# First layer's experts with their tokens as the stationary operand

## The chip, the cores and the metric

One core of a Trainium2 chip runs the whole program. The metric is the time of one execution in device microseconds; of several runs the median counts.

## The reference

Two layers over 256 context tokens and 512 latent tokens of width 1024. Each layer has a mixer and then a mixture of experts in which every expert picks its tokens. The change concerns the experts of the first layer, where context and latent tokens are picked apart, 32 and 64 of them for each of 16 experts (in the second layer latent tokens alone):

```python
aff = softmax(h @ w_router)
vals, idx = lax.top_k(aff.T, cap)            # cap = 2 * tokens / 16 : 64 latent, 32 context
xs = h[idx]
hid = silu(xs @ w_e_gate[e]) * (xs @ w_e_up[e])     # 1024 -> 1408
ys = (hid @ w_e_down[e]) * vals                     # 1408 -> 1024
out = zeros.at[idx].add(ys)
```

All of it is in fp32. An expert's three matrices are 3 x 1408 x 1024 x 4 bytes, 17.3 MB, and are read once from HBM.

## The kernel before

Each engine has its own hand-written program; they meet in semaphores. The experts of a layer run one after the other, in a loop over 15 of them and a 16th written out (`expert`, L1003, inside PE's `moe`, L961). The weights pass through a ring of three slots of 16 KB a partition. An expert has nine pieces: gate and up in turn for columns 0 to 511, 512 to 1023 and 1024 to 1407 (2 MB, the last two 1.5 MB), then down in three pieces of 4, 4 and 3 blocks of 128 rows. SP's program issues them in this order (`piece`, L2382); before each it waits until PE has finished the piece that held the slot (`freed`, L2393).

In the first layer (`two` is false) the **weights are stationary** in gate and up: for every 128 columns and each of 8 row blocks, two products load 64 columns of the weight each and move the 96 tokens (64 latent, 32 context) through it (L1026). The halves go to partitions 0 to 63 and 64 to 127 of the same bank, so that the result has the hidden columns on the partitions and needs no turning:

```python
lo, c0 = 64 * half, f * P + 64 * half
ins = pe.matmul(b[lo:lo + 64, f * cap:(f + 1) * cap], w[:, k, c0:c0 + 64], e_xs[:, k, 0:cap], ...)
```

ScalarE takes silu of gate, VectorE multiplies by up into `e_hidT`, for each of the three column groups while PE is at the next. In the down product (L1053) the hidden values of 96 tokens are stationary and 512 columns of the down weight move, one product for each half of the output, in banks 6 and 7. ScalarE (L1138) and VectorE (L1592) evict a half each, times the token's weight, GpSimd adds the rows to HBM by an indirect DMA (L2265).

The next expert's tokens are chosen while the current one is computed: VectorE makes a selection matrix (`select`), PE turns it into row numbers (`choose`, L986, after the first two pieces), GpSimd gathers the rows (L2256), PE turns the rows (`turn_rows`, L999, before down) and VectorE scales them into `e_xs`.

The second layer has 64 tokens only, and there the **tokens are stationary** already: two products of 64 token columns, each with its own half of the weight columns moving (L1017, L1018), the hidden values turned by PE (`turn_hidden`, L1038) and copied by ScalarE, and a down product on two column halves. Elsewhere the conditioning's rows (`ada_rows`, L539) use four groups of 32 columns. L473 (`stir`) are products whose results nobody reads, L760 and L769 belong to the mixer, and L919 is the product with `w_out`, the last before the routing.

Of the kernel before, what the change touches and what calls it, by code (L numbers as in the profile page):

```python
# [19 lines left out]
ALU = mybir.AluOpType  # L20
AF = mybir.ActivationFunctionType
AX = mybir.AxisListType
P = 128

D = 1024
# [6 lines left out]
NE = 16  # L32
# [10 lines left out]
PIECES_EXP = 9  # L43
ADA_FIRST = 4
# [12 lines left out]
for _L in range(DEPTH):  # L57
    for _i, _name in enumerate(layer_pieces(_L)):
        PIECE[_L, _name] = N_IN[_L] + _i
    N_EXP.append(N_IN[_L] + len(layer_pieces(_L)))  # L60
    N_IN.append(N_EXP[_L] + PIECES_EXP * NE)
# [95 lines left out]
def hybrid_layers(nc, I, out, stop=None):  # L157
    ctx = ExitStack()
    with ctx:
# [31 lines left out]
        def pk(name):  # L191
# [7 lines left out]
                 "const_in", "pack_in", "x_in", "w_in0", "w_in1", "w_in2", "out_done", "x_new", "amod",  # L199
# [5 lines left out]
                 "rows_in", "rows_t", "xs", "gu", "silu", "hid", "hid_t", "hid_f", "ys", "ys_a", "ys_d", "scat", "put"] + [f"f_back{t}" for t in range(NT)]  # L205
# [25 lines left out]
        def run(n, cols):  # L231
            s = (n % SLOTS) * SLOT
            return ring[:, s:s + cols]
# [164 lines left out]
        e_sg = xr[:, 4 * T + FF:4 * T + FF + 1024].rearrange("p (b n) -> p b n", b=2)  # L398
        e_row = xr[:, 0:2048].rearrange("p (j n) -> p j n", j=2)
# [31 lines left out]
        s_sel = small[:, 504:506]  # L431
# [17 lines left out]
        def _(pe):  # L449
# [511 lines left out]
            def moe(L):  # L961
# [18 lines left out]
                n0 = N_EXP[L]  # L980

                def choose():

                    pe.wait_ge(sems["sel"], c.nth("sel"))
                    for t in QT:
                        ins = pe.matmul(banks[5][0:cap, 0:2], e_sel[:, t, 0:cap], e_ta[:, t, :], start=(t == QT[0]), stop=(t == QT[-1]))  # L986
                    if two:

                        for t in QT:
                            ins = pe.matmul(banks[5][64:64 + cap, 0:2], e_sel[:, t, 0:cap], e_ta[:, t, :],  # L990
                                            start=(t == QT[0]), stop=(t == QT[-1]))
                    ins.then_inc(sems["chosen"], 1)

                def turn_rows():
# [3 lines left out]
                    for k in range(KD):  # L998
                        ins = pe.transpose(banks[2 + k // 4][:, (k % 4) * cap:(k % 4 + 1) * cap], e_rows[0:cap, k * P:(k + 1) * P],  # L999
# [3 lines left out]
                def expert(e, last):  # L1003
# [4 lines left out]
                    def gate_up(g):  # L1008

                        for u in range(2):  # L1010
# [3 lines left out]
                            for k in range(KD if two else 0):  # L1014
# [5 lines left out]
                            for f in range(0 if two else n // P):  # L1020

                                b = banks[(0, 2, 0)[g] + u]
                                for k in range(KD):
                                    for half in range(2):
                                        lo, c0 = 64 * half, f * P + 64 * half
# [1530 lines left out]
```

## Time and profile before

| what | us |
|---|---|
| median of 3 runs | 3892.45 |
| lowest, highest | 3889.42, 3892.87 |
| profiled execution | 3899.97 |
| its span in the trace | 3898.2 |

The profile is of one execution. Its busy times are by engine: PE is TensorE's products, PEld its weight loads, DVE VectorE, ACT ScalarE, POOL GpSimd, SP the queue that issues DMAs. A product in fp32 appears as two records. Starts of records on PE are measured, and ends are modelled, so that one record's duration overlaps the next one's; the distance between starts is what PE spends. The two layers' expert stages lie at 1336 to 2153 us and 3182 to 3868 us of the span.

### The profile page before, as it was taken

Reading aid. Unit: us, or ns where it says so; the run is one execution under the profiler, and the core shown is the slowest. Engines: PE = TensorE matmul, PEld = TensorE weight load, DVE = VectorE, ACT = ScalarE, POOL = GpSimd, SP = SyncE. Lnnn points to the kernel's source line nnn. Section 1 sums busy time; section 2 is a strip of 40 time slices with the busy share of each in tenths; the row PEclk is TensorE's granted clock in tenths of the full one; section 3 lists DMA queues with packets and bytes.
Section 4 is the critical chain, followed back from the end, with each engine's and each line's share of the span. In section 5 each row is a group of like instructions: output and inputs, shape, how many; then the busy total and the mean of one; then the engine's idle time right before and its main releaser. Section 6 shows DMA issues by size and latency. Waiting matters only on the chain.

```text
span 3898.2 us, 63116 instructions
## 1 busy us (share of the span) xinstructions
PE 3598.3 (92%) x26404; PEld 2509.2 (64%) x26404; DVE 1096.8 (28%) x2418; ACT 698.3 (18%) x1332; POOL 129.9 (3%) x188
## 2 busy tenths in 40 slices
PE   7999999999999999999999999998989997888886
PEld 4565766767785877777777766756667664444443
DVE  1433323426612411111110453315264231111112
ACT  2322212012213100000000432221122211010101
POOL 0000100000000000000000000000000000000000
PEclk8999999999899999999999999898989999999998
DMA  5652010020112399999999302020201249999997
GB/s 202 248 209 73 22 54 22 12 76 28 45 37 81 137 346 356 356 355 358 355 353 352 140 3 73 22 76 11 73 31 49 76 179 410 409 410 413 413 412 314
DMA packets 100540, 739.73 MB, mean 190 GB/s; under 512 B 7968, under 2 KB 14240, under 8 KB 60464
## 3 DMA queue, kind: packets, MB, share of 16 engines
q1 hardware_dynamic: 88208, 692.67, 45.1%
q0 software_dynamic: 12192, 45.14, 4.0%
q8 instruction: 94, 1.54, 0.2%
q14 instruction: 46, 0.38, 0.0%
HBM read 712.57 MB, written 25.21 MB: 189 GB/s over the span
## 4 chain that ended last, share of the span: by engine, by line
PE 74%; DMA 16%; DVE 5%; ACT 3%; issue 1%; DVEq 0%; SPq 0%; POOL 0%; ACTq 0%; POOLq 0%
PE psum L568 13%; PE psum L1026 10%; PE psum L1053 10%; PE psum L496 7%; DMA ring<-in_w_e_gate 6%; DMA ring<-in_w_e_down 6%; PE psum L489 5%; DMA ring<-in_w_e_up 4%; PE psum L919 4%; PE psum L473 3%; PE psum L1017 3%; PE psum L570 3%; PE psum L683 3%; PE psum L701 2%; PE psum L503 2%; PE psum L788 2%
## 5 line engine op out<-in xcount | busy, mean ns | idle before, releaser
L568 PE MATMUL psum<-HT,ring 128*128 128x256 f32 x2560 | 623.9, 400 | 17.9 <-DVEq L1664 7.8
L568 PEld LDWEIGHTS psum<-HT,ring 128*128 128x128 f32 x2560 | 509.0, 202 | 121.1 <-issue 28.5
L1053 PE MATMUL psum<-ring,work 128*96 128x512 f32 (+1 forms) x1408 | 466.2, 595 | 23.5 <-DMA ring<-in_w_e_down 23.4
L1026 PE MATMUL psum<-work,ring 128*64 128x96 f32 x11264 | 475.4, 246 | 5.3 <-issue 3.6
L1026 PEld LDWEIGHTS psum<-work,ring 128*64 128x64 f32 x11264 | 466.6, 137 | 20.8 <-issue 17.5
L1017 PE MATMUL psum<-ring,work 128*64 128x256 f32 x1536 | 368.3, 396 | 100.9 <-DMA ring<-in_w_e_gate 71.0
L1017 PEld LDWEIGHTS psum<-ring,work 128*64 128x64 f32 x1536 | 210.9, 142 | 233.7 <-DMA ring<-in_w_e_gate 86.4
L1053 PEld LDWEIGHTS psum<-ring,work 128*96 128x96 f32 (+1 forms) x1408 | 166.4, 150 | 288.3 <-issue 254.7
L1018 PE MATMUL psum<-ring,work 128*64 128x256 f32 (+1 forms) x1536 | 349.3, 367 | 0.0
L496 PE MATMUL psum<-ring,HT 128*128 128x512 f32 (+1 forms) x768 | 276.0, 521 | 0.0
L1138 ACT ACTIVATE work<-psum,small 128x768 f32<-128x768 f32 (+3 forms) x176 | 131.0, 744 | 785.3 <-PE psum L1053 491.4
L496 PEld LDWEIGHTS psum<-ring,HT 128*128 128x128 f32 x768 | 145.8, 190 | 127.3 <-issue 120.5
L1141 ACT ACTIVATE work<-psum 128x512 f32<-128x512 f32 (+8 forms) x232 | 110.2, 475 | 630.1 <-PE psum L496 236.9
L489 PE MATMUL psum<-HT,ring 128*128 128x256 f32 (+5 forms) x688 | 216.4, 476 | 0.3 <-issue 0.3
L1018 PEld LDWEIGHTS psum<-ring,work 128*64 128x64 f32 x1536 | 193.2, 141 | 1.0
L1592 DVE TENSOR_SCALAR work<-psum,small 128x64 f32<-128x64 f32 (+3 forms) x122 | 52.9, 434 | 478.9 <-PE psum L1053 430.8
L1138 ACT ACTIVATE YT<-psum,pack 128x256 f32<-128x256 f32 x160 | 75.7, 473 | 614.2 <-PE psum L570 569.7
L489 PEld LDWEIGHTS psum<-HT,ring 128*128 128x128 f32 (+2 forms) x688 | 123.3, 181 | 90.6 <-issue 76.2
L1138 ACT ACTIVATE X<-psum 128x384 f32<-128x384 f32 (+3 forms) x112 | 43.3, 387 | 755.1 <-PE psum L1026 420.5
L570 PE MATMUL psum<-YT 128*128 128x256 f32 x640 | 164.2, 379 | 0.0
L473 PE MATMUL psum<-const 128*128 128x256 f32 x632 | 148.2, 393 | 0.0
L919 PE MATMUL psum<-ring,X 128*128 128x512 f32 x320 | 140.5, 598 | 4.1 <-DVEq L2034 2.1
(177 smaller groups left out, 3253.7 us busy)
## 6 DMA issues: line engine op xcount, KB each, us to landing
ring<-in_w_e_gate SPq DMA_DIRECT2D x64, 2048.0 KB, 9.6
ring<-in_w_e_up SPq DMA_DIRECT2D x64, 2048.0 KB, 12.3
ring<-in_w_e_down SPq DMA_DIRECT2D x64, 2048.0 KB, 9.9
ring<-in_w_ada SPq DMA_DIRECT2D x24, 2048.0 KB, 9.8
ring<-in_w_e_gate SPq DMA_DIRECT2D x32, 1536.0 KB
ring<-in_w_e_up SPq DMA_DIRECT2D x32, 1536.0 KB, 8.9
ring<-in_w_e_down SPq DMA_DIRECT2D x32, 1536.0 KB, 9.5
ring<-in_w_gate SPq DMA_DIRECT2D x16, 2048.0 KB, 9.0
```

Source lines behind the costliest of these rows:

```text
L473: pe.matmul(b[:, 0:256], ident, const[:, 0:256], start=True, stop=True)
L489: ins = pe.matmul(b[0:M, 0:n], w[:, k, c0:c0 + M], HT[:, k, off:off + n], start=(k == 0), stop=(k == KD - 1))
L496: ins = pe.matmul(b[:, 0:n], HT[:, k, t * P:(t + 1) * P], w[:, k, c0:c0 + n], start=(k == 0), stop=(k == KD - 1))
L568: pe.matmul(b[:, 0:256], w[:, k, d4 * P:(d4 + 1) * P], HT[:, k, off:off + 256], start=(k == 0), stop=(k == KD - 1))
L570: ins = pe.matmul(b[:, 256:512], wbr[:, m % 2, i, d4 * P:(d4 + 1) * P], YT[:, n_ % 2, i, off:off + 256], start=(i == 0), stop=(i == 1))
L683: ins = pe.matmul(b[:, m, at:at + ln], q(it, m), k(it, m, at, ln), start=True, stop=True)
L919: ins = pe.matmul(b[:, :], mT[:, k, t * P:(t + 1) * P], w[:, k, :], start=(k == 0), stop=(k == KD - 1))
L1017: pe.matmul(b[0:64, 0:256], e_xs[:, k, 0:64], w[:, k, 0:256], start=(k == 0), stop=(k == KD - 1))
L1018: ins = pe.matmul(b[64:128, 0:n - 256], e_xs[:, k, 0:64], w[:, k, 256:n], start=(k == 0), stop=(k == KD - 1))
L1026: ins = pe.matmul(b[lo:lo + 64, f * cap:(f + 1) * cap], w[:, k, c0:c0 + 64], e_xs[:, k, 0:cap], start=(k == 0), stop=(k == KD - 1))
L1053: ins = pe.matmul(banks[6 + half][lo:lo + cap, :], e_hidT[:, at, 0:cap], w[:, k, half * 512:half * 512 + 512], start=(f == 0), stop=(f == ...
L1138: c.seq(act.activation(*a, **kw))
```

## The change

In the first layer, tokens become the stationary operand. An expert has twelve pieces through four slots of 12 KB a partition: four of gate and four of up, each two blocks of 128 rows with all 1408 columns, then down in blocks of 3, 3, 3 and 2. For each row block PE makes four products with the 64 latent tokens stationary and 352 weight columns moving, on two halves of 64 columns, and four with the 32 context tokens stationary and 384 columns moving, on four groups of 32 columns. The four context groups overlap by 64 columns, so that all have 384. When up is complete, VectorE multiplies in three parts, PE turns the result in eight transposes of up to 128 columns, one of 64 and two small products with the identity for the upper halves, with the turning of the next expert's rows in between, and ScalarE copies three parts to SBUF. Down is split too: latent tokens on two halves with 512 output columns each (bank 6), context tokens on four groups with 256 each (bank 7). Evictions become three on each of ScalarE and VectorE. `choose` also makes 64- and 32-column groups, writes to bank 7, and stands after the first piece, behind a wait for the evictions of the expert before. The first four pieces of the stage wait for all three old slots; the first three weights of layer 1 wait for the last two down pieces. The weights of layer 0 are stored in the new order ahead of the launch. Layer 1 keeps its form.

```diff
+SUBS = 4
+SUB = SLOTS * SLOT // SUBS
+PIECES_K = 12
+GU = (8, 6)
+YS = (4, 3)
+FF_HALF = FF // 2
+DOWN_K = ((3, 9, 4), (10, 0, 6), (1, 7, 2), (8, 5))
+LAT_AT = {3: 0, 9: 64, 4: 128, 10: 192, 0: 256, 6: 320, 1: 384, 7: 448, 2: 512, 8: 576, 5: 640}
+CTX_AT = {3: 704, 0: 736, 9: 768, 6: 800, 4: 832, 1: 864, 10: 896, 7: 928, 5: 960, 2: 992, 8: 1056}
...
+        def sub(i, cols):
+            s = ((i + 2) % SUBS) * SUB
             return ring[:, s:s + cols]
...
+        k_hid = xr[:, 4 * T:4 * T + 2 * FF_HALF - 320]
+        k_sg = xr[:, 4 * T + 1088:4 * T + 2176]
+        k_hidT = area(14 * D + KD * CAPS, 1088)
+        k_cut = ((0, 0, 352), (1, 352, 704), (2, 704, 1088))
...
+                picked = banks[5][:, 0:4] if two else banks[7][:, 256:260]
+                turned = 2 if two else 3
...
+                    for t in range(CT, NT):
+                        for lo in (0, 64):
+                            ins = pe.matmul(picked[lo:lo + CAP_L, 0:2], e_sel[:, t, 0:CAP_L], e_ta[:, t, :],
+                                            start=(t == CT), stop=(t == NT - 1))
+                    for t in range(0 if two else CT):
+                        for q in range(4):
+                            ins = pe.matmul(picked[32 * q:32 * q + CAP_C, 2:4], e_sel[:, t, CAP_L:CAPS], e_ta[:, t, :],
+                                            start=(t == 0), stop=(t == CT - 1))
...
+                def expert_both(e, last):
+                    def wpiece(i):
+                        pe.wait_ge(sems[f"we_in{(i + 2) % SUBS}"], (e * 3 + (i // SUBS + 1)) * 16)
+
+                    def product(i, b):
+
+                        wpiece(i)
+                        w = sub(i, 2 * FF).rearrange("p (k n) -> p k n", k=2)
+                        for j in range(2):
+                            k = 2 * (i % 4) + j
+                            on = {"start": k == 0, "stop": k == KD - 1}
+                            for x, c0, c1 in k_cut[0:2]:
+                                for half in range(2):
+                                    lo = 64 * half
+                                    ins = pe.matmul(banks[b + x][lo:lo + CAP_L, 0:352], e_xs[:, k, 0:CAP_L],
+                                                    w[:, j, half * FF_HALF + c0:half * FF_HALF + c1], **on)
+                                if k == KD - 1 and b:
+                                    ins.then_inc(sems["up"], 1)
+                            for q in range(4):
+                                s = (q // 2) * FF_HALF + (q % 2) * 320
+                                ins = pe.matmul(banks[b + 2][32 * q:32 * q + CAP_C, 0:384], e_xs[:, k, CAP_L:CAPS],
+                                                w[:, j, s:s + 384], **on)
+                        ins.then_inc(sems["gu"], 1)
+
+                    def turn_hidden(between):
+
+                        def turn(b, at, hid, lo, hi, r0=0, r1=P):
+                            return pe.transpose(banks[b][0:hi - lo, at:at + r1 - r0], hid[r0:r1, lo:hi], ident[r0:r1, r0:r1])
+
+                        def turn_high(b, at, hid, lo, r0, r1):
+                            return pe.matmul(banks[b][64:128, at:at + r1 - r0], hid[r0:r1, lo:lo + 64], ident[r0:r1, r0:r1],
+                                             start=True, stop=True)
+
+                        lat, ctx_ = k_hid[:, 0:FF_HALF], k_hid[:, FF_HALF:FF_HALF + 384]
+                        pe.wait_ge(sems["hid"], c.nth("hid"))
+                        pe.nop(nofuse=True)
+                        turn(0, 0, lat, 0, 128)
+                        turn(0, 128, lat, 128, 256)
+                        pe.wait_ge(sems["hid"], c.nth("hid"))
+                        pe.nop(nofuse=True)
+                        turn(0, 256, lat, 320, 448)
+                        turn(0, 384, lat, 448, 576).then_inc(sems["hid_t"], 1)
+                        turn(1, 0, lat, 576, 704)
+                        turn(1, 128, lat, 256, 320, 0, 64)
+                        turn_high(1, 128, lat, 256, 64, P)
+                        between()
+                        pe.wait_ge(sems["hid"], c.nth("hid"))
+                        pe.nop(nofuse=True)
+                        turn(1, 192, ctx_, 0, 128)
+                        turn(1, 320, ctx_, 128, 256).then_inc(sems["hid_t"], 1)
+                        turn(2, 0, ctx_, 256, 384)
+                        turn_high(2, 0, ctx_, 256, 64, 96).then_inc(sems["hid_t"], 1)
+
+                    def down(i):
+
+                        wpiece(2 * KD // 2 + i)
+                        w = sub(2 * KD // 2 + i, len(DOWN_K[i]) * D).rearrange("p (k n) -> p k n", n=D)
+                        for j, f in enumerate(DOWN_K[i]):
+                            on = {"start": (i, j) == (0, 0), "stop": f == DOWN_K[-1][-1]}
+                            if (i, j) == (0, 0):
+                                pe.wait_ge(sems["hid_f"], c.nth("hid_f"))
+                            for half in range(2):
+                                lo = 64 * half
+                                pe.matmul(banks[6][lo:lo + CAP_L, :], k_hidT[:, LAT_AT[f]:LAT_AT[f] + CAP_L],
+                                          w[:, j, half * 512:half * 512 + 512], **on)
+                        if i == 0:
+                            pe.wait_ge(sems["hid_f"], c.nth("hid_f", 2))
+                        for j, f in enumerate(DOWN_K[i]):
+                            on = {"start": (i, j) == (0, 0), "stop": f == DOWN_K[-1][-1]}
+                            for q in range(4):
+                                ins = pe.matmul(banks[7][32 * q:32 * q + CAP_C, 0:256], k_hidT[:, CTX_AT[f]:CTX_AT[f] + CAP_C],
+                                                w[:, j, q * 256:q * 256 + 256], **on)
+                        ins.then_inc(sems["ys"], 1)
+
+                    pe.wait_ge(sems["xs"], c.nth("xs"))
+                    product(0, 0)
+                    pe.wait_ge(sems["ys_a"], c.nth("ys_a"))
+                    pe.wait_ge(sems["ys_d"], c.nth("ys_d"))
+                    if not last:
+                        choose()
+                    for i in range(1, 4):
+                        product(i, 0)
+                    for i in range(4, 8):
+                        product(i, 3)
+
+                    def next_rows():
+                        if not last:
+                            pe.wait_ge(sems["idx_next"], c.nth("idx_next"))
+                            turn_rows()
+
+                    turn_hidden(next_rows)
+                    for i in range(4):
+                        down(i)
 
                 choose()
                 stir_bank(banks[0], 14)
                 turn_rows()
                 stir_bank(banks[0], 5)
                 pe.wait_ge(sems["idx_next"], c.nth("idx_next"))
-                per = {"xs": 1, "sel": 1, "idx_next": 1, "rows_in": 16, "ys_a": 1, "ys_d": 1, "hid_f": 3} | ({"hid": 3} if two else {})
+                per = {"xs": 1, "sel": 1, "idx_next": 1, "rows_in": 16, "ys_a": 1, "ys_d": 1, "hid_f": 3, "hid": 3}
...
+                def hidden_both():
+
+                    act.wait_ge(sems["gu"], c.nth("gu", 4))
+                    for x, c0, c1 in k_cut:
+                        do(k_sg[:, c0:c1], banks[x][:, 0:c1 - c0], AF.Silu)
+                        act.sem_inc(sems["silu"], 1)
+                    c.nth("gu", 4)
+                    for x, c0, c1 in ((0, 0, 512), (1, 512, 960), (2, 960, 1088)):
+                        act.wait_ge(sems["hid_t"], c.nth("hid_t"))
+                        copy(k_hidT[:, c0:c1], banks[x][:, 0:c1 - c0])
+                        act.sem_inc(sems["hid_f"], 1)
...
+                    act.wait_ge(sems["ys"], c.nth("ys", YS[L]))
+                    do(e_ys[0:CAP_L, 0:512], banks[6][0:CAP_L, :], AF.Copy, scale=s_sel[0:CAP_L, 1, 0:1])
+                    for q in range(2 if cap != 64 else 0):
+                        do(e_ys[CAP_L:CAPS, 256 * q:256 * q + 256], banks[7][32 * q:32 * q + CAP_C, 0:256], AF.Copy,
+                           scale=s_sel[32 * q:32 * q + CAP_C, 1, 1:2])
...
+                def hidden_both():
+                    for x, c0, c1 in k_cut:
+                        dve.wait_ge(sems["silu"], c.nth("silu"))
+                        if x < 2:
+                            dve.wait_ge(sems["up"], c.nth("up"))
+                        else:
+                            dve.wait_ge(sems["gu"], c.nth("gu", 8))
+                        tt(k_hid[:, c0:c1], k_sg[:, c0:c1], banks[3 + x][:, 0:c1 - c0], ALU.mult)
                         dve.sem_inc(sems["hid"], 1)
...
+                    dve.wait_ge(sems["ys"], c.nth("ys", YS[L]))
+                    ts(e_ys[0:CAP_L, 512:1024], banks[7 if cap == 64 else 6][64:64 + CAP_L, :], s_sel[64:64 + CAP_L, 1, 0:1], ALU.mult)
+                    for q in range(2, 4 if cap != 64 else 2):
+                        ts(e_ys[CAP_L:CAPS, 256 * q:256 * q + 256], banks[7][32 * q:32 * q + CAP_C, 0:256],
+                           s_sel[32 * q:32 * q + CAP_C, 1, 1:2], ALU.mult)
...
-                if n >= SLOTS:
+                if L and n < N_IN[L] + SLOTS:
+                    sp.wait_ge(sems["ys"], YS[0] * NE - (2 if n == N_IN[L] else 0))
+                elif n >= SLOTS:
...
+                def piece_both(e, i):
+                    if i < 8:
+                        cols, s = 2 * FF, (i % 4) * 2 * FF * P
+                        src = I[("w_e_gate", "w_e_up")[i // 4]]
+                    else:
+                        cols, s = len(DOWN_K[i - 8]) * D, 3 * (i - 8) * D * P
+                        src = I["w_e_down"]
+                    sp.dma_start(sub(i, cols), src[L, e, s:s + cols * P].rearrange("(p x) -> p x", p=P)
+                                 ).then_inc(sems[f"we_in{(i + 2) % SUBS}"], 16)
...
+                if L == 0:
+                    for i in range(SLOTS):
                         need(sp, n0 + i - SLOTS)
...
+                    for i in range(PIECES_K):
+                        if i >= SUBS:
+                            freed_both(0, i)
+                        piece_both(0, i)
+                        if i == SUBS - 1:
+                            sp.wait_ge(sems["aff"], L + 1)
+                            sp.dma_start(packs[:, :], I["pack"][L + 1]).then_inc(sems["pack_in"], 16)
```

## Rows read from the trace of the kernel before

**Rows 1.** The page: the span, and busy time, share and records of PE.
```profile
span 3898.2 us, 63116 instructions
...
PE 3598.3 (92%) x26404; PEld 2509.2 (64%) x26404; DVE 1096.8 (28%) x2418; ACT 698.3 (18%) x1332; POOL 129.9 (3%) x188
```

**Rows 2.** Windows: both expert stages (busy by engine in page order; clock, DMA share, GB/s).
```profile
1336.00:2152.60 816.60, 806.69 (x12268) 606.70 (x12268) 99.11 (x275) 51.76 (x78) 35.73 (x30) 1.00 0.93 350
...
3181.68:3831.00 649.32, 537.37 (x4015) 301.16 (x4016) 76.32 (x224) 65.63 (x135) 35.05 (x30) 0.97 1.00 408
```

**Rows 3.** Timeline of PE (start, us; [idle before]): an expert of layer 0.
```profile
1440.22 10.78 PE L1026 MATMUL psum<-work,ring 128*64 128x96 f32 x256
1450.93 1.18 PE L986 MATMUL psum<-X 128*96 128x2 f32 x12
1452.04 18.70 PE L1026 MATMUL psum<-work,ring 128*64 128x96 f32 x448
1470.67 0.88 PE L999 MATMUL psum<-const,X 96*128 96x96 f32 x8
1471.39 19.05 PE L1053 MATMUL psum<-ring,work 128*96 128x512 f32 x44
1490.37 1.87 PE L1026 MATMUL psum<-work,ring 128*64 128x96 f32 x40
```

**Rows 4.** Waits of PE, 1336 to 2153 (us in total, times, longest).
```profile
PE psum L1053 <- DMA ring<-in_w_e_down: 5.3, 6, 1.4
PE psum L1026 <- issue: 3.6, 4, 1.7
```

**Rows 5.** Timeline of PE: four 32-column groups, then 128 columns.
```profile
142.30 1.93 PE L539 MATMUL psum<-ring,small 128*32 128x512 f32 x16
144.16 1.05 PE L548 MATMUL psum<-const,work 128*128 128x2 f32 x8
```

**Rows 6.** Timeline of PE, layer 1: pairs of 64 columns, then the choice.
```profile
3313.04 0.38 PE L1017 MATMUL psum<-ring,work 128*64 128x256 f32 x1
...
3317.36 0.38 PE L1017 MATMUL psum<-ring,work 128*64 128x256 f32 x1
3317.36 0.38 PE L1018 MATMUL psum<-ring,work 128*64 128x256 f32 x1
3317.57 0.40 PE L986 MATMUL psum<-X 128*64 128x2 f32 x5
...
3317.98 0.43 PE L990 MATMUL psum<-X 128*64 128x2 f32 x5
```

**Rows 7.** Timeline of PE, layer 1: turning, rows, first piece of down.
```profile
3337.68 0.44 PE L1038 MATMUL psum<-const,X 128*128 128x128 f32 x2
3338.05 0.71 PE L999 MATMUL psum<-const,X 64*128 64x64 f32 x8
3339.07 3.65 PE L1053 MATMUL psum<-ring,work 128*64 128x512 f32 x16 [0.31 <-DMA ring<-in_w_e_down]
3342.66 0.53 PE L1038 MATMUL psum<-const,X 128*128 128x128 f32 x2
```

**Rows 8.** Timeline of PE: from 8 rows to 64 rows.
```profile
374.36 1.50 PE L760 MATMUL psum<-const,work 8*128 8x8 f32 x22
375.78 1.57 PE L769 MATMUL psum<-work 64*128 64x512 f32 x4
```

**Rows 9.** Groups by line and form, 1336 to 2180.
```profile
L1588 DVE TENSOR_TENSOR work<-X,psum 128x384 f32<-128x384 f32 x32 | 17.7, 554 | 269.7 <-PE psum L1026 269.7
...
L1592 DVE TENSOR_SCALAR work<-psum,small 96x512 f32<-96x512 f32 x16 | 12.0, 747 | 268.7 <-PE psum L1053 268.7
...
L1141 ACT ACTIVATE X<-psum 128x512 f32<-128x512 f32 x4 | 2.4, 597 | 8.0 <-PE psum L958 8.0
```

**Rows 10.** Timeline of PE: the end of w_out's product, and layer 1's first product.
```profile
1264.48 3.60 PE L919 MATMUL psum<-ring,X 128*128 128x512 f32 x8
...
2195.09 7.07 PE L489 MATMUL psum<-HT,ring 128*128 128x256 f32 x32
```

More of the change, by code:

```diff
@@ L1013, in gate_up @@
                             w = slot(n0 + 2 * g + u, n)
-                            for k in range(KD if two else 0):
+                            for k in range(KD):
                                 b = banks[(0, 2, 0)[g] + u]
@@ L1019, in gate_up @@
                                                 start=(k == 0), stop=(k == KD - 1))
[L1020 to L1025, printed above, removed]
-                                        ins = pe.matmul(b[lo:lo + 64, f * cap:(f + 1) * cap], w[:, k, c0:c0 + 64], e_xs[:, k, 0:cap],
-                                                        start=(k == 0), stop=(k == KD - 1))
                             ins.then_inc(sems["gu"], 1)
@@ L1034, in turn_hidden @@
                         b = banks[(4, 5, 4)[g]]
-                        for j in range(2 if two else 0):
+                        for j in range(2):
                             rows = P if 4 * g + 2 + j < NF else 64
@@ L2121, in now_chosen @@
                     copy(idx[0:cap, 1:2], idx[0:cap, 0:1])
-                    copy(s_sel[0:both, 1:2], s_sel[0:both, 0:1])
+                    copy(s_sel[:, 1, 0:1 + (cap != 64)], s_sel[:, 0, 0:1 + (cap != 64)])
                     dve.sem_inc(sems["idx_now"], 1)
@@ L2327, in need @@
             else:
[L2329 to L2332 removed]
+                raise KeyError(n)
         @block.sync
@@ L2398, in freed @@
                     if i < 6:
[L2399 removed]
+                        sp.wait_ge(sems["gu"], e * 6 + (L * NE * GU[0] + i + 1))
                     else:
[L2401 to L2412 removed]
@@ L2530, in row_pieces, with row_pairs, row_triples @@
                            for r in range(0, f, 512)], -1)
+def row_pairs(w):
+    E, d, f = w.shape
+    at = lambda a, b: list(range(a * P, b * P))
+    cols = (at(3, 5) + at(5, 6)[:64] + at(0, 3) + at(9, 11) + at(5, 6)[64:] + at(6, 9))
+    return w[:, :, cols].reshape(E, d // (2 * P), 2, P, f).transpose(0, 1, 3, 2, 4).reshape(E, -1)
+def row_triples(w):
+    E, f, d = w.shape
+    rows = w.reshape(E, NF, P, d)
+    return np.concatenate([rows[:, list(of)].transpose(0, 2, 1, 3).reshape(E, -1) for of in DOWN_K], -1)
 def kernel(**inputs):
```

147 lines of the change are left out of this document (70 added, 77 removed).

## Prediction

> **What bounds the kernel now.** I read the windows first, then one expert on PE, PE's waits, and last the places where TensorE goes from one operand size to another. PE is busy 92% of the span [rows 1]. In the first layer's expert stage, 816.6 us for 16 experts or 51.0 us each, it is busy 807 us at granted clock 1.00, the upper of its two levels (2.4 GHz), while DMA moves 350 GB/s; in the second layer's stage PE is busy 83% and DMA moves 408 GB/s without a pause, 649.3 us for 15 experts or 43.3 us each [rows 2]. So the stage that changes is bound by PE, and DMA could go 17% faster. One expert from 1440.22 to 1490.37 takes 50.15 us with no gap: gate and up 10.71 and 18.63, choice of the next tokens 1.11, turning their rows 0.72, down 18.98 [rows 3]. Over the stage PE waits 5.3 us for the down pieces and 3.6 us for "issue" [rows 4]; over half of the 14.2 us by which 816.6 exceeds 16 x 50.15. The question is thus what PE needs for an expert in the new form, and whether anything new stops it.
>
> **Prices of a pass.** A product in fp32 leaves two records, called passes here. A pass of 512 columns takes 18.98/44 = 0.43 us [rows 3]; one of 256 columns 4.32/20 = 0.216 us, on both 64-column halves at once, since L1017 and L1018 start together [rows 6]. Both are 0.84 ns a column, so 352 columns cost 0.297 us and 384 cost 0.324. Do four 32-column groups run at once? The kernel has one such line: 16 records of 512 columns follow each other on four groups in 144.16-142.30 = 1.86 us [rows 5], against 4 x 0.429 = 1.716 for full fourfold overlap and 3.4 for twofold. They do.
>
> **What a change of size costs.** The same row has 0.144 us more than its four passes. Eight passes of 512 on 64-column halves followed by 128-column transposes take 3342.66-3339.07 = 3.59 us instead of 3.43, 0.158 more [rows 7]. The gate and up records fit both 128 passes in 10.71 us and 224 in 18.63 only with 0.0825 us a pass and 0.15 us for each stretch [rows 3]. Where the line changes but the size stays 64 (L1018 to L986, 3317.36 to 3317.57) there is one pass between the starts and nothing more [rows 6]. So each uninterrupted stretch of one size costs about 0.15 us beyond its passes: the array empties, and the next weights aren't loaded ahead. No row has 64 next to 32 columns. Bounds: nothing, as between equal sizes [rows 6], or 0.158 [rows 7]. The nearest case, between two sizes that are both less than full, is L760 (8 rows) to L769 (64 rows): 22 records in 1.42 us, at 0.061 each 0.07 more [rows 8], where little was in flight. I take 0.15.
> The Trainium skill, TensorEngine Tiling (Array Packing), Key Properties, says that changing the tiling mode, not just the tile, drains TensorE; by it 64 to 32 columns is such a change and the sum below holds, and without a drain it would be 6 us an expert lower.
>
> **The change, an expert at a time.**
> - Gate and up. Each of 8 row blocks, twice: latent tokens, 2 x 2 passes of 352 columns on two halves, 1.19 us, plus 0.15; context tokens, 2 passes of 384 on four groups, 0.65, plus 0.144. That is 2.13 us, x16 = 34.1. The passes alone are 29.4, the 29.3 of today with its two stretches: the form gains nothing here and pays 32 stretches.
> - Down. Latent 11 x 2 x 0.429 = 9.44 (both halves of the output at once), context 11 x 2 x 0.216 = 4.75, 8 stretches 1.2: 15.4 against 18.98. The gain, 3.6 us, is here.
> - Choice. 16 records on 64 columns (about 0.65 us by the same form in layer 1, L986 and L990, [rows 6]) and 16 on 32 columns, 0.1 to 0.3, two stretches: 1.1. It moves behind the first piece and now waits there for the evictions, as its result lies in bank 7. Everything on PE is queued behind it; the first piece, 4.3 us, covers DVE's 0.75 [rows 9] plus two quarter evictions and the selection after them, about 3 us.
> - Turning. Eight transposes of 128 columns at 0.11 ((3338.05-3337.68-0.15)/2, [rows 7]), the rows 0.72, two small products of 64 columns, four stretches: 2.4 us where 0.72 stood. The multiplies (0.55, [rows 9]) of the first two thirds fall under the last context pass, the third and the copies to SBUF (0.60 for 512 columns) under the turning of rows and the first down passes, so I put nothing for the seam.
> Sum: 34.1 + 15.4 + 1.1 + 2.4 = 53.0, against 50.15 undisturbed.
> - DMA. 17.3 MB an expert in 53 us is 326 GB/s, below the 350 of now; the four smaller slots wait for PE as the three do. I put 0.2 us of waits for today's 0.9, bounds 0 and 0.9. The period is 53.2 against 51.0, +2.2 us, x16 = +35. The loop body has far fewer instructions (8 products a row block where 22 stood), so most of the 3.6 us of "issue" goes: -3.
> - Ends. All four slots wait for the last use of w_out, near 1268, and 6.3 MB at 408 GB/s are 15 us, done long before 1336 [rows 2, 10]; the pack load waits behind them with the same cover. Two of layer 1's first three loads now wait for the very last down product; their layer's first product is at 2195 and the stage ends near 2153 [rows 2, 10]. Extra evictions after the last down product lie open: +1.
> Together +33 us. The profiled execution took 3899.97 us, span 3898.2 and 1.8 around it, 7.5 above the median 3892.45; the difference is carried over to the median: **3925 us**.
>
> **Rivals.**
> - *No drain between 64 and 32 columns* (faster). Place: the 40 stretches in products and down; price 0.15 each, 6 us. PE would need 47.0, still over DMA's 43.3; with 0.9 of waits 47.9, 16 x 3.1 = 50 us less, 3842. The turning point is 0.09 us a stretch, where 47.0 + 0.2 + 40 x 0.09 is today's 51. For it: no row has this pair. Against it: every other change of size shown costs about 0.15.
> - *The price is near that point* (no change), by smaller drains on fewer columns or a gain that I miss: 3885 to 3900. Rows 8 give 0.07, but the last record there has 8 columns.
> - *The seam opens* (slower still). Today gate, up and multiply are pipelined in three groups; now all of the hidden values come at the end of up. If three multiplies and the first copy stand bare, 1.6 + 0.6 + 0.5 of signals = 2.7 us, x16 = 43 more, 3967. Against it: the orders above leave each about half a microsecond.
> - *Four groups overlap only in twos* (much slower). The context passes, 16 x 0.65 + 4.75 = 15.1 us an expert, would double: x16 = 242 more, near 4165. The 1.86 us for 16 records speak against it, since twofold overlap would take 3.4 [rows 5]. The Trainium skill, TensorE: Matmul & The Clock Gate, Measured speedup vs the span model, has 2.38 for three column tiles, 0.79 of full. Scaled so, the context passes would take 19.1 us, an estimate, and the time would be near 3989; the trace, with 1.716 of 1.86 us in full overlap, is closer to full and decides.
>
> **How the numbers follow.** Forecast 0.76, no drain 0.10, near the turning point 0.07, seam 0.05, overlap in twos 0.02. A measurement can tell about 0.2% of this kernel, 8 us. Within the forecast 0.7 to 1.0 us around 53 gives 3910 to 3940. The range reaches down to no change and up towards the opened seam: 3887 to 3952, leaving out the drain-free case and the far end of the seam. Faster 0.12, same 0.09, slower 0.79.
>
> **What would show it.** In the changed profile a k step (latent to latent) takes 2.1 us if the drain is there, 1.83 if not; a stretch of 352 columns and one of 384 alternate; a down piece of three blocks takes 4.2 us or 3.9; the stage takes near 850 us, at granted clock 1.00, DMA near 335 GB/s. A stage below 816 us, or PE waiting for DVE or ACT at the turning by over 0.5 us an expert, would prove the forecast wrong.

## The result, and the profile of the changed kernel

The changed kernel is **slower**, by half a percent: median 3913.18 us (3910.66 to 3920.2, 5 runs) against 3892.45 of the kernel before in the same session (3886.57 to 3899.44, 5 runs). The ratio is 1.0055, with an interval of 1.0037 to 1.0072; that is 14 to 28 us, and the difference of the medians is 20.7. The profiled execution took 3911.94 us, its span is 3910.2.

The page of the changed kernel: PE is as busy as before, with a fifth fewer records (against [rows 1]).

```profile
span 3910.2 us, 53154 instructions
...
PE 3619.9 (93%) x21172; PEld 2182.6 (56%) x21172; DVE 1116.0 (29%) x2466; ACT 737.0 (19%) x1412; POOL 130.3 (3%) x188
```

Windows of the changed kernel, over the first layer's stage with the wait that ends it, over its first expert, and over 650 us of the second layer's stage; the columns are those of [rows 2].

```profile
1329.10:2171.60 842.50, 839.45 (x7016) 290.67 (x7016) 119.77 (x327) 90.46 (x159) 36.03 (x31) 1.00 0.91 339
1329.10:1381.65 52.55, 52.55 (x441) 18.26 (x442) 5.92 (x18) 2.84 (x6) 0.95 (x1) 1.00 0.80 287
3195.00:3845.00 650.00, 537.18 (x4027) 298.99 (x4028) 76.41 (x225) 66.12 (x136) 35.11 (x30) 0.97 1.00 409
```

PE is busy 839.45 us in the stage, at granted clock 1.00, and it is busy without a gap: in the first expert 52.55 of 52.55 us. The second layer's stage is as it was. One expert on PE in the timeline of the changed kernel (start, us, line and form; compare [rows 3]):

```profile
1329.10 1.40 PE L1103 MATMUL psum<-ring,work 128*64 128x352 f32 x8 [0.77 <-DVEq L2253]
...
1333.33 0.63 PE L1006 MATMUL psum<-X 128*64 128x2 f32 x16
1333.89 0.31 PE L1010 MATMUL psum<-X 128*32 128x2 f32 x16
1334.13 1.40 PE L1103 MATMUL psum<-ring,work 128*64 128x352 f32 x8
1335.46 0.85 PE L1109 MATMUL psum<-ring,work 128*32 128x384 f32 x8
1336.24 1.40 PE L1103 MATMUL psum<-ring,work 128*64 128x352 f32 x8
...
1363.76 0.99 PE L1116 MATMUL psum<-const,X 128*128 128x128 f32 x6
...
1366.08 0.30 PE L1119 MATMUL psum<-const,X 32*64 32x32 f32 x2
1366.31 2.79 PE L1152 MATMUL psum<-ring,work 128*64 128x512 f32 x12
1369.03 1.50 PE L1159 MATMUL psum<-ring,work 128*32 128x256 f32 x24
1370.46 2.79 PE L1152 MATMUL psum<-ring,work 128*64 128x512 f32 x12
...
1381.65 1.40 PE L1103 MATMUL psum<-ring,work 128*64 128x352 f32 x8
```

Read it by distances between starts. A k step is what PE does for one row block of gate or of up: a latent stretch (L1103) and a context stretch (L1109). Choice 0.80 (1333.33 to 1334.13), gate and up 33.86 (the rest of 1329.10 to 1363.76, 16 k steps of 2.116), turning 2.55 (to 1366.31), down 15.34 (to 1381.65): 52.55 us. Every one of the 15 experts of the loop takes this time, and the written-out one, without choice and rows, takes 51.15 (2117.41 to 2168.55). 15 x 52.55 + 51.15 = 839.4, so the stage holds no stall. PE's waits in the stage of the changed kernel say the same:

```profile
PE psum L975 <- DVEq L1758: 5.1, 1, 5.1
PE psum L1103 <- DVEq L2253: 0.8, 1, 0.8
```

The first belongs to the mixer behind the stage (about 4.1 us before), the second to the very first expert. No row names DMA or "issue", where [rows 4] had both.

**Where the time went.** From the first product to the last one's end the stage takes 839.5 us (1329.10 to 2173.70 - 5.15), by the same measure 816.7 before: +22.7. An expert costs 2.40 more (x15 = 36.0), the last one 2.8 more (51.15 against 50.15 - 1.83 without choice and rows). The stage before was 16.1 us longer than such undisturbed experts, 9.9 of them with PE idle, and of these 16.1 nothing is left: 36.0 + 2.8 - 16.1 = +22.7. Outside, the profiled execution gave 6.9 us back ahead of the stage, 2.3 between the stages and 1.9 in the second one, and lost 0.5 after it, hence only +12.0 between the two spans. The 6.9 us lie where the change touches nothing, and in other kernels of this study, all unchanged there, the stage began between 1328 and 1335 us (1336 before); the medians, 20.7 apart, are nearer to the stage.

### The profile page after: what moved, and what is told of

Its sections match the earlier page's. It is cut to its first block, busy times and chain, and to the rows that moved or that the text cites. A ratio compares the mean times of both kernels' runs of the same rounds, so it can differ in the third digit from the quotient of the medians.

```text
span 3910.2 us, 53154 instructions
## 1 busy us (share of the span) xinstructions
PE 3619.9 (93%) x21172; PEld 2182.6 (56%) x21172; DVE 1116.0 (29%) x2466; ACT 737.0 (19%) x1412; POOL 130.3 (3%) x188
## 4 chain that ended last, share of the span: by engine, by line
PE 78%; DMA 13%; DVE 5%; ACT 3%; issue 1%; DVEq 0%; SPq 0%; POOL 0%; ACTq 0%; POOLq 0%
PE psum L585 13%; PE psum L1103 9%; PE psum L513 7%; DMA ring<-in_w_e_gate 5%; PE psum L506 5%; PE psum L1109 5%; PE psum L1152 4%; DMA ring<-in_w_e_down 4%; PE psum L936 4%; PE psum L1037 3%; PE psum L490 3%; PE psum L587 3%; PE psum L700 3%; PE psum L718 2%; DMA ring<-in_w_e_up 2%; PE psum L1159 2%
## 5 line engine op out<-in xcount | busy, mean ns | idle before, releaser
L1103 PE MATMUL psum<-ring,work 128*64 128x352 f32 x2048 | 359.4, 472 | 0.8 <-DVEq L2253 0.8
L1037 PEld LDWEIGHTS psum<-ring,work 128*64 128x64 f32 x1536 | 212.7, 143 | 233.2 <-DMA ring<-in_w_e_gate 86.6
L1240 ACT ACTIVATE work<-psum 128x512 f32<-128x512 f32 (+9 forms) x280 | 133.1, 475 | 898.5 <-PE psum L1116 269.1
L1237 ACT ACTIVATE work<-psum,small 128x768 f32<-128x768 f32 (+3 forms) x208 | 146.0, 702 | 640.9 <-DVEq L1825 251.1
L1700 DVE TENSOR_TENSOR X<-X,psum 128x352 f32<-128x352 f32 (+3 forms) x112 | 48.1, 430 | 744.2 <-PE psum L1038 417.7
L1103 PEld LDWEIGHTS psum<-ring,work 128*64 128x64 f32 x2048 | 124.2, 136 | 226.2 <-issue 225.6
L1109 PE MATMUL psum<-ring,work 128*32 128x384 f32 x2048 | 218.3, 498 | 0.0
L1038 PEld LDWEIGHTS psum<-ring,work 128*64 128x64 f32 x1536 | 194.9, 142 | 0.0
L1704 DVE TENSOR_SCALAR work<-psum,small 128x64 f32<-128x64 f32 (+2 forms) x154 | 68.6, 446 | 426.1 <-PE psum L1159 214.7
L1064 PE MATMUL psum<-ring,work 128*64 128x512 f32 x704 | 160.8, 598 | 19.8 <-DMA ring<-in_w_e_down 19.8
L1152 PE MATMUL psum<-ring,work 128*64 128x512 f32 x704 | 165.2, 601 | 0.0
L1237 ACT ACTIVATE X<-psum 128x352 f32<-128x352 f32 (+3 forms) x112 | 43.8, 391 | 613.4 <-PE psum L1038 333.4
```

Of the source, the lines that this page charges most:

```text
L1037: pe.matmul(b[0:64, 0:256], e_xs[:, k, 0:64], w[:, k, 0:256], start=(k == 0), stop=(k == KD - 1))
L1038: ins = pe.matmul(b[64:128, 0:n - 256], e_xs[:, k, 0:64], w[:, k, 256:n], start=(k == 0), stop=(k == KD - 1))
L1064: ins = pe.matmul(banks[6 + half][lo:lo + CAP_L, :], e_hidT[:, at, 0:CAP_L], w[:, k, half * 512:half * 512 + 512], start=(f == 0), stop=(f ...
L1103: ins = pe.matmul(banks[b + x][lo:lo + CAP_L, 0:352], e_xs[:, k, 0:CAP_L], w[:, j, half * FF_HALF + c0:half * FF_HALF + c1], **on)
L1109: ins = pe.matmul(banks[b + 2][32 * q:32 * q + CAP_C, 0:384], e_xs[:, k, CAP_L:CAPS], w[:, j, s:s + 384], **on)
L1152: pe.matmul(banks[6][lo:lo + CAP_L, :], k_hidT[:, LAT_AT[f]:LAT_AT[f] + CAP_L], w[:, j, half * 512:half * 512 + 512], **on)
```

## The experiments

Theory: PE is the bound, the new form pays about 0.145 us for every stretch of one operand size, and the gain in down doesn't make up for 32 such stretches in gate and up plus the longer turning. Rivals: the context products don't overlap fully; or the new order of pieces and the evictions hold PE. Counts of product records are the timeline's, each with a weight load beside it; in the expectations they are 8 higher, the eight transposes of rows being taken twice.

**1. The same products, grouped by piece** (`e1_by_piece`): latent products of both row blocks first, then context.

```diff
                                 if k == KD - 1 and b:
                                     ins.then_inc(sems["up"], 1)
+                        for j in range(2):
+                            k = 2 * (i % 4) + j
+                            on = {"start": k == 0, "stop": k == KD - 1}
                             for q in range(4):
```

> In each piece of gate and up, both row blocks' latent products come first and both context products after them: 16 stretches fewer an expert, the same passes. Theory (each change between 64- and 32-column groups costs about 0.14 us): the piece goes from 4.24 to 3.95 us, an expert from 52.55 to 50.3, 36 us less in all, near 3877, under the kernel before. Rival (the context passes themselves overlap less than fully, or the new banks and weights cost the time): the piece stays at 4.24 and the time near 3913.

Measured: 3876.24 us (7 runs; before 3891.07), ratio 0.9966 (0.9954 to 0.9977). An expert takes 50.19 us. PE's timeline of this kernel:

```profile
1388.13 2.59 PE L1103 MATMUL psum<-ring,work 128*64 128x352 f32 x16
1390.65 1.50 PE L1112 MATMUL psum<-ring,work 128*32 128x384 f32 x16
1392.08 2.59 PE L1103 MATMUL psum<-ring,work 128*64 128x352 f32 x16
```

A piece takes 3.95 us where two k steps took 4.23. Sixteen stretches fewer saved 52.55 - 50.19 = 2.36 us, **0.148 each**, with every product kept. That alone turns the slower kernel into a faster one.

**2. No change of size in gate and up** (`e2_same_size`): context on two groups of 64 columns; half of its gate and up columns are left out.

```diff
-                            for q in range(4):
-                                s = (q // 2) * FF_HALF + (q % 2) * 320
-                                ins = pe.matmul(banks[b + 2][32 * q:32 * q + CAP_C, 0:384], e_xs[:, k, CAP_L:CAPS],
+                            for q in range(2):
+                                s = q * FF_HALF
+                                ins = pe.matmul(banks[b + 2][64 * q:64 * q + 64, 0:384], e_xs[:, k, CAP_C:CAPS],
```

> The four context products on 32-column groups become two on 64-column groups with the same 384 columns moving (32 latent tokens more as weights), so half of the context's gate and up columns are left out; the number of passes in time and the banks stay. Theory: no change of size is left in gate and up, a row block takes 1.84 us instead of 2.12, an expert 48.1, 72 us less than 3913. Rival (the extra 0.29 us of a row block comes from other weights or another bank): it stays at 2.12. A second rival, that at 48 us an expert the weights are late: PE then waits for DMA in the products.

One run: 3860.71 us, 20 over the time expected, though the step is the one expected. PE's timeline:

```profile
1440.35 1.35 PE L1103 MATMUL psum<-ring,work 128*64 128x352 f32 x8
1441.53 0.81 PE L1109 MATMUL psum<-ring,work 128*64 128x384 f32 x4
1442.18 1.35 PE L1103 MATMUL psum<-ring,work 128*64 128x352 f32 x8
```

The k step is 1.83 us, the passes' own 4 x 0.297 + 2 x 0.324, and 2.116 - 1.83 = 0.29 is what two changes of size cost. The banks and the alternation of latent and context products are the same in both kernels, so neither is the cost. Weight loads show where it arises. Here the first context weights are loaded 0.29 us, a whole pass, ahead of their product at 1441.53:

```profile
1441.24 0.14 PEld L1109 LDWEIGHTS psum<-ring,work 128*64 128x64 f32 x2 [0.15 <-issue]
```

In the changed kernel, across the change of size, they are loaded only as their product starts:

```profile
1337.58 0.16 PEld L1109 LDWEIGHTS psum<-ring,work 128*32 128x32 f32 x8 [0.54 <-issue]
1337.58 0.85 PE L1109 MATMUL psum<-ring,work 128*32 128x384 f32 x8
```

Of the 20 us, 6 lie in the stage (775 against 769; weight loads wait 6.4 us for up pieces and 9.9 for the selection), the rest outside it, in a single run.

**3. Fewer changes of size, order alternating** (`e4_turns`): grouped as in 1, and pieces 2, 4, 6 and down pieces 1, 3 begin with context, so that equal sizes meet: 14 stretches where there were 42.

```diff
+                        for part in ((context, latent) if i in (2, 4, 6) else (latent, context)):
+                            ins = part()
...
+                        for part in ((context, latent) if i % 2 else (latent, context)):
+                            ins = part()
```

> Latent and context parts by piece as in the run before, and their order turned from piece to piece so that equal sizes meet, in gate and up, in the choice (context first) and in down: 14 stretches an expert instead of 42. Theory: 28 x 0.144 = 4.0 us less an expert, 48.5, 65 us less in all, 3848 if the weights keep up; a piece then takes 3.8 us for 1.44 MB, 379 GB/s beside 15 of the gathers, close to the 408 of layer 1, so up to 0.9 us an expert of waits, 3863. Rival: 3913.

Measured: 3858.47 us (4 runs), ratio 0.9909 (0.9892 to 0.9926). An expert takes 48.76, of which down 14.82. 28 stretches at 0.145 are 4.1 us; saved were 3.8. The choice now comes before VectorE's selection is done: its weight loads wait 10.2 us over the stage (8.8 in the changed kernel), of which PE loses about 0.2 an expert. Run 4 tests this.

**4. Choice one piece later** (`e9_later_choice`): as 3, with the choice behind the second piece.

```diff
                     product(0, 0)
+                    product(1, 0)
                     pe.wait_ge(sems["ys_a"], c.nth("ys_a"))
...
-                    for i in range(1, 4):
+                    for i in range(2, 4):
```

> The kernel with turned orders, and the choice after the second piece instead of the first, in the order in which equal sizes meet (second piece context first, choice latent first). Theory (in that kernel the choice waited for VectorE's selection, 0.2 us an expert): 48.5 instead of 48.76 us, 4 us less, near 3854. Rival (the choice is then late for the gather of rows): PE waits at the turning of the rows, slower.

Measured: **3854.71 us** (4 runs; before 3892.07), ratio 0.9904 (0.9881 to 0.9926): of the kernels that leave nothing out the one with the lowest median, though its runs (3852.56 to 3861.19) overlap those of run 3 (3850.03 to 3863.34). An expert takes 48.49 in 11 of 15 turns of the loop, and 52.55 - 48.49 = 4.06 is 28 stretches at 0.145. The wait for the selection is gone from the weight loads. Windows over its stage:

```profile
1329.80:2105.10 775.30, 775.18 (x7016) 330.11 (x7012) 116.93 (x320) 88.81 (x156) 35.74 (x30) 1.00 0.96 367
```

The same 7016 records as in the changed kernel take 775.2 us of PE instead of 839.5; nothing but their order differs.

**5 and 6. A change of size doubled** (`e7_between_32`, `e8_between_64`): a product with two columns between the two latent pairs, in 14 of 16 row blocks, once on four groups of 32, once on two of 64. Nobody reads its result.

```diff
+                                for q in range(4 if i and x == 0 else 0):
+                                    pe.matmul(banks[6][32 * q:32 * q + CAP_C, 400:402], e_xs[:, k, CAP_L:CAPS], w[:, j, 0:2],
+                                              start=True, stop=True)
```

> The changed kernel with a product of 2 columns on each of four 32-column groups put between the two pairs of 64-column products of a row block, in 14 of 16 row blocks: two more stretches each and two very short passes; its result isn't used. Theory (a change of size costs 0.14 us): about 0.3 us each, 4.2 us an expert, 67 us more in all, near 3980. Rival (any other product in between costs that): the same as the next run.

> The same product of 2 columns in the same place on two groups of 64 columns, so that the size doesn't change. Theory: the two short passes alone, 0.06 us each, 1.6 us an expert, 25 us more, near 3938. Rival: the same as the run before.

One run each: 3986.62 and 3942.41 us; an expert 57.03 and 54.13, +4.48 and +1.58. PE's timeline with four groups of 32 in between:

```profile
1399.88 0.81 PE L1103 MATMUL psum<-ring,work 128*64 128x352 f32 x4
1400.62 0.24 PE L1108 MATMUL psum<-ring,work 128*32 128x2 f32 x8
1400.79 0.81 PE L1103 MATMUL psum<-ring,work 128*64 128x352 f32 x4
1401.54 0.85 PE L1112 MATMUL psum<-ring,work 128*32 128x384 f32 x8
```

And with two of 64:

```profile
1400.57 0.81 PE L1103 MATMUL psum<-ring,work 128*64 128x352 f32 x4
1401.21 0.23 PE L1108 MATMUL psum<-ring,work 128*64 128x2 f32 x4
1401.30 0.79 PE L1103 MATMUL psum<-ring,work 128*64 128x352 f32 x4
1402.02 0.85 PE L1112 MATMUL psum<-ring,work 128*32 128x384 f32 x8
```

The latent pair ahead of the small product takes 0.74 us before a 32-column product and 0.64 before a 64-column one; with the small product itself (0.17 against 0.09) and the pair behind it the two kernels differ by 2.90/14 = 0.21 us a row block. It is the change of size that costs, not the added instruction alone. The kernel with 32-column groups also has four more of these small records in a row block, which these two runs don't tell apart from the change of size; run 1, which keeps every record, does.

**7. Down as it was** (`e5_down_96`): gate, up and turning new, down with 96 columns stationary.

```diff
-                                pe.wait_ge(sems["hid_f"], c.nth("hid_f"))
+                                pe.wait_ge(sems["hid_f"], c.nth("hid_f", 3))
...
-                                pe.matmul(banks[6][lo:lo + CAP_L, :], k_hidT[:, LAT_AT[f]:LAT_AT[f] + CAP_L],
+                                ins = pe.matmul(banks[6 + half][0:CAPS, :], k_hidT[:, CAPS * f:CAPS * f + CAPS],
                                           w[:, j, half * 512:half * 512 + 512], **on)
...
-                            for q in range(4):
-                                ins = pe.matmul(banks[7][32 * q:32 * q + CAP_C, 0:256], k_hidT[:, CTX_AT[f]:CTX_AT[f] + CAP_C],
-                                                w[:, j, q * 256:q * 256 + 256], **on)
```

> The down product goes back to 96 columns of weights with 512 moving, one product for each half of the output; its hidden values are taken from mixed places, so the output of the first layer's experts isn't the reference's. Theory (the gain of the change lies in down): down goes from 15.3 to 19.0 us, an expert to 56.3, 59 us more, near 3972. Rival (down is paced by its weights, or by evictions): no change.

One run: 3998.2 us, 26 over the time expected. PE's timeline:

```profile
1429.27 0.30 PE L1119 MATMUL psum<-const,X 32*64 32x32 f32 x2
1430.46 19.09 PE L1151 MATMUL psum<-ring,work 128*96 128x512 f32 x44 [0.90 <-ACTq L1602]
1449.49 1.40 PE L1103 MATMUL psum<-ring,work 128*64 128x352 f32 x8
```

Down takes 19.03, as expected: its new form is worth 3.69 us. What the expectation missed is the 0.90 us of idle time: here the first down product needs all three of ScalarE's copies, not the first, and the seam opens. The turning grows by 0.97 us an expert; 16 x 0.97 = 16 of the 26; the other 10 lie outside the stage, in a single run.

**8. The new down alone** (`e6_down_only`): the kernel before with down, choice and evictions of the change. If down is where the gain lies, this should keep it and pay nothing.

```diff
+                        def context():
+                            for k in range(kk):
+                                f = 4 * i + k
+                                for q in range(4):
+                                    ins = pe.matmul(banks[7][32 * q:32 * q + CAP_C, 0:256], e_hidT[:, f, CAP_L:CAPS],
+                                                    w[:, k, q * 256:q * 256 + 256], start=(f == 0), stop=(f == NF - 1))
+                            return ins
...
+                        for part in ((latent,) if two else (context, latent) if i == 1 else (latent, context)):
+                            ins = part()
```

> The kernel before with one part of the change alone: the down product on 64- and 32-column groups with its evictions and its choice; gate and up keep stationary weights, nine pieces and three slots. Theory (the change gains in down and loses in gate and up): gate and up 29.3, choice 0.8, rows 0.7, down 14.8 us, so 45.7 an expert; the weights then need 379 GB/s beside 15 of the gathers, near the 408 of layer 1, so 0 to 2 us of waits; 46.7, 70 us less than before in all, near 3823. Rival (DMA has no more to give in this layout): the down gain turns into waits for weights and the time stays near 3892.

Measured: 3998.99 us (4 runs; before 3892.07), ratio 1.0273 (1.0251 to 1.0295). The expectation missed by 176 us. PE's timeline of this kernel, from down to the next expert:

```profile
1540.67 3.65 PE L1055 MATMUL psum<-ring,work 128*64 128x512 f32 x16 [0.25 <-DMA ring<-in_w_e_down]
...
1554.01 1.50 PE L1063 MATMUL psum<-ring,work 128*32 128x256 f32 x24
1560.90 1.23 PE L1027 MATMUL psum<-work,ring 128*64 128x96 f32 x12 [5.39 <-issue]
1566.98 12.09 PE L1027 MATMUL psum<-work,ring 128*64 128x96 f32 x244 [4.85 <-issue]
```

Down is as short as hoped (1540.67 to about 1555.5), but two pauses of some 5 us stand at the head of the loop, "issue", so nothing that the profile shows was waited for. Over the stage:

```profile
PE psum L1027 <- issue: 143.3, 32, 5.8
```

The pauses cost more than their own length. From the first record behind the first pause on, the granted clock is 0.50, the lower of the two levels (1.2 GHz), and it is back at 1.00 from 1570.70 (window, busy by engine, clock, DMA share, GB/s):

```profile
1560.90:1570.70 9.80, 4.95 (x58) 4.65 (x60) 0.00 (x0) 0.00 (x0) 0.00 (x0) 0.50 0.58 176
```

A gate or up pass takes 0.16 us there and 0.0825 at full clock. Over the stage the passes that are slow in this way come to some 35 us, so pauses and clock together cost about 178 us, as much as the expectation missed by. The page's line of instruction traffic in this kernel:

```profile
q8 instruction: 222, 3.64, 0.4%
```

The kernel before has 94 packets and 1.54 MB there. The loop's body has 876 product records here, 768 before, 441 in the changed kernel. New theory: the body no longer stays at hand and is brought in again at each turn of the loop.

**9 and 10. Less code in the loop** (`e10_less_code`, `e11_least_code`): as 8, gate and up with seven and with six of the eight row blocks.

```diff
-                                for k in range(KD):
+                                for k in range(KD - 1):
```

> The kernel before with the new down product alone, and the last of the eight row blocks of gate and up left out (44 of 352 products an expert), so that the first layer's experts aren't the reference's: the loop body has 796 product records where the one before has 776 and the run with the whole of gate and up 884. Theory (in that run the loop body had to be fetched again for every expert, two pauses of 5 us that the trace calls issue and 222 instead of 94 packets on the instruction queue): the pauses and the packets go, PE needs 42 us an expert, the weights 43.3 or somewhat more with three slots, so 44 to 46 us an expert, 3780 to 3815. Rival (the pauses come from the new down product or its signals): they stay at 10 us an expert, and the time is near 3940.

> As the run with one row block of gate and up left out, with two of eight left out (88 of 352 products an expert; the output isn't the reference's): 708 product records in the loop body, under the 776 of the kernel before. Theory (a body that is longer than some 776 to 796 records is fetched anew for each expert): no pauses called issue after the first experts, 80 to 100 packets on the instruction queue, an expert bound by its weights at 43.3 to 46 us, 3770 to 3815. Rival (the pauses belong to the down product or its signals): 10 us of issue an expert as in the two runs before, near 3980.

One run each. With seven blocks, 788 records in the body, the pauses stayed: 3984.29 us, 221 packets; my limit had been too high. With six, 700 records, they went: 3831.12 us. Waits of PE in the stage, with seven blocks:

```profile
PE psum L1027 <- issue: 144.5, 33, 6.1
```

Waits of PE with six:

```profile
PE psum L1027 <- DMA ring<-in_w_e_up: 50.8, 36, 2.6
PE psum L1027 <- DMA ring<-in_w_e_gate: 37.8, 29, 3.0
PE psum L1055 <- DMA ring<-in_w_e_down: 11.1, 10, 2.2
```

The page's line of instruction traffic with six blocks (packets, MB, share of 16 engines):

```profile
q8 instruction: 94, 1.54, 0.2%
```

PE then waits 99.7 us for weights, while DMA moves 378 GB/s over the stage and not the 408 of [rows 2], so that an expert takes 47.3 us and not 43.3: the time came out above what was expected.

**11. No loop** (`e12_no_loop`): as 8, the first layer's experts written out one after the other on PE.

```diff
+                else:
+                    for e in range(NE - 1):
+                        expert(e, False)
```

> The kernel before with the new down product alone, nothing left out, and PE's sixteen experts written out one after the other instead of a loop of fifteen. The code is fetched once for each expert either way, some 220 packets. Theory (the 5 us pauses come from the jump back to the loop's start, where nothing has been fetched ahead): they go, up to 2.4 us an expert of issue stay, as in the first expert of the kernel before, and with DMA waits an expert takes 46 to 49 us, 3820 to 3865. Rival (any fetch between the weights' transfers makes PE wait): 10 us an expert of issue, 3999.

Measured: 3884.07 us (10 runs; before 3891.92), ratio 0.9977 (0.9959 to 0.9995). Waits of PE:

```profile
PE psum L1027 <- issue: 28.7, 35, 2.3
PE psum L1027 <- DMA ring<-in_w_e_gate: 15.2, 20, 2.5
```

The same products without the jump back lose 28.7 us to "issue" and not 143.3, so the pauses belong to the jump back over a body of that length; the granted clock of the stage is 0.99 here and 0.91 with the jump. The gain expected of the new down is still missed by 19 us or more: an expert takes 47 to 53 us. What those 28.7 us wait for is open; 192 packets of instructions suggest that written-out code has to arrive too, but no run shows that PE waits for it.

## Why the prediction was right, and where it was off

**Direction and mechanism held.** The forecast was 3925, slower at 0.79; measured were 3913.18, +20.7 where it had +33. PE was the bound and stayed it; nothing new stopped it. Several sizes were off, nearly all of them on the high side:

- **Change of size.** Taken at 0.15 (latent) and 0.144 (context), bounds 0 and 0.158. Runs 1, 2 and 4 give 0.148, 0.144 and 0.145; the doubled changes of runs 5 and 6, around a product of two columns, only some 0.10, for which no run shows the reason. The drain-free rival (3842) is refuted: the k step that it names, 1.83 us, is that of run 2, where gate and up have no change of size, and not that of the changed kernel. That the next weights aren't loaded ahead was argued in the prediction; the weight loads beside run 2 show it. The Trainium skill, TensorEngine Tiling (Array Packing), Key Properties, has it that a change of the tiling mode drains TensorE; the 0.29 us of a k step agree with it for 64 and 32 columns.
- **Gate and up** 34.1, measured 33.86 (k step 2.116 for 2.13). **Down** 15.4, measured 15.34, its gain 3.6 by the timeline and 3.69 by run 7.
- **Four groups at once.** Six passes of 256 columns on four groups take 1369.03 to 1370.46 = 1.43 us, 6 x 0.215 + 0.14: full overlap, and the rival of twofold overlap is out.
- **Mis-sized terms.** The choice was put at 1.1 and measured 0.80, the turning at 2.4 and measured 2.55; the sum was 53.0 and is 52.55, over 16 experts 7 us too much. The 0.2 us of waits that I kept in each expert (3.2 in all) are nothing: no wait for DMA is left in the stage. And I took the last expert as one like the others, 1.4 us too much; against that stand 3 us of "issue" that I subtracted once more. Together the stage was to take 16 x 53.2 - 3 = 848.2 and took 839.5: 9 of the 12 us by which the forecast is high. The other 3 lie outside it: +1 was put there for the ends, and the wait behind the last down product did grow by that (4.06 to 5.15 us), but the medians lie 2 us closer together than the stages.
- **Seam.** Taken at nothing; in the changed kernel the turning runs into down without a gap (1366.08, 1366.31). Run 7 shows how near it is: with all three copies to wait for instead of one, 0.97 us an expert.
- **Near the turning point**, a rival with 0.07: no, the price, 0.145, is near the upper of the two bounds. What does bring the kernel below the one before is the number of changes, as runs 1, 3 and 4 show; the prediction named 32 stretches as the cost and didn't ask whether the order could do with fewer.

## What to carry to other kernels

Count the changes of operand size on TensorE as a cost of their own, about 0.145 us each here, and order the products so that equal sizes meet: the same 7016 records took 839.5 or 775.2 us. Price a new form by its stretches as well as by its columns; narrow groups pay where the stretches are long, as in down. And before one half of a change is taken alone, look at what else it alters: with the new down alone the loop body grew from 768 to 876 records, and the kernel was 107 us slower than the one before; without the loop it was 8 us faster, where run 8 was expected to gain 70.

## What the hardware showed that I had not expected

- A loop body's length on PE has a step in its price. At 768, 700 and 441 product records no pause and 89 to 94 packets of instructions; at 788 and 876 two pauses of about 5 us an expert, 221 to 222 packets, and a granted clock of 0.90 to 0.91 over the stage. The Trainium skill, Runtime: NRT & Kernel Launch, Instruction fetch mechanics, tells that a taken branch to code that isn't at hand forces a DMA fetch before execution goes on; run 11, without the branch, agrees in that the long pauses went.
- A stage bound by PE alone can be regular to a hundredth of a us: 15 experts of 52.55 or 52.56 us.
- What no edit touched, ahead of the stage, differs by up to 8 us between single executions (the stage begins between 1328.0 and 1336.0), as large as some effects sought here; the length of the stage, read from starts, was the steadier measure.
